# Two transformer stacks on one core: where the softmax division of attention is applied, and which engine rounds the latent tiles

**Trace summary.** One profiled execution on the slowest core, in us unless ns is written; L12 is line 12 of the kernel. 1 busy time (PEld: TensorE's weight loads), 2 busy tenths in 40 slices (PEclk: granted clock), 3 DMA queues, 4 the chain that ended last, 5 costly groups with the idle time before them and its releaser, 6 DMA issues.

```text
span 3389.6 us, 47920 instructions
## 1 busy us (share of the span) xinstructions
PE 3334.5 (98%) x18368; PEld 2740.6 (81%) x18368; DVE 2094.2 (62%) x2991; ACT 1541.7 (45%) x2418; POOL 2007.8 (59%) x2336
## 2 busy tenths in 40 slices
PE   9999999999999999999999999999999999999999
PEld 8888868888888888758888886788788877888887
DVE  5556776644764477876645678326766685238667
ACT  4334554333533355575333547434444566334444
POOL 6555655555655557754665558555655676546664
PEclk9999999999999999999999999999999999999999
DMA  5223303233232412202332220123222210332321
GB/s 175 81 86 120 104 26 120 80 112 112 81 106 87 136 61 94 84 2 85 125 112 100 81 87 23 61 90 125 100 100 87 92 60 14 98 114 88 111 100 62
DMA packets 89267, 303.42 MB, mean 90 GB/s; under 512 B 10448, under 2 KB 15056, under 8 KB 88656
## 3 DMA queue, kind: packets, MB, share of 16 engines
q1 hardware_dynamic: 86928, 298.27, 26.0%
q10 hardware_dynamic: 2112, 2.10, 0.2%
HBM read 296.13 MB, written 2.10 MB: 88 GB/s over the span
## 4 chain that ended last, share of the span: by engine, by line
PE 44%; DVE 10%; issue 2%; POOL 1%; ACT 1%; DMA 0%; DVEq 0%; ACTq 0%; POOLq 0%
PE bank L426 8%; PE bank L427 8%; PE bank L428 8%; PE bank L983 3%; PE bank L985 3%; PE bank L984 3%; PE bank L1324 1%; DVE red L1347 1%; PE scores L1270 1%; PE bank L2437 1%; PE bank L1289 1%; PE bank L2438 1%; PE bank L2439 1%; POOL extra_lo L415 1%; DVE sqsum L584 1%
## 5 line engine op out<-in xcount | busy, mean ns | idle before, releaser
L415 POOL TENSOR_TENSOR w_lo<-w_raw,w_hi 128x256 fp32r<-128x256 f32 x1754 | 1380.2, 822 | 1048.8 <-ACT w_hi L388 798.4
L426 PE MATMUL bank<-xh,w_hi 128*128 128x512 f32 x2544 | 994.2, 391 | 4.1 <-issue 1.5
L428 PE MATMUL bank<-xh,w_lo 128*128 128x512 f32 x2544 | 988.6, 389 | 0.0
L427 PE MATMUL bank<-xl,w_hi 128*128 128x512 f32 x2544 | 988.4, 389 | 0.0
L388 ACT ACTIVATE w_hi<-w_raw 128x1024 fp32r<-128x1024 f32 (+2 forms) x485 | 498.9, 1039 | 672.4 <-DMA w_raw<-in_ffn_up 272.1
L426 PEld LDWEIGHTS bank<-xh,w_hi 128*128 128x128 f32 x2544 | 477.8, 188 | 103.8 <-issue 3.2
L428 PEld LDWEIGHTS bank<-xh,w_lo 128*128 128x128 f32 x2544 | 477.6, 188 | 99.8
L427 PEld LDWEIGHTS bank<-xl,w_hi 128*128 128x128 f32 x2544 | 477.9, 188 | 96.7 <-issue 0.5
L1106 DVE TENSOR_TENSOR y_tok<-y_tok,bank 128x512 f32<-128x512 f32 x232 | 157.5, 685 | 224.0 <-PE bank L985 224.0
L415 POOL TENSOR_TENSOR extra_lo<-extra_raw,w_hi 128x256 fp32r<-128x256 f32 x208 | 187.1, 932 | 138.9 <-ACT w_hi L388 119.4
L1140 DVE TENSOR_TENSOR work<-bank,sqsum 128x512 f32<-128x512 f32 x88 | 60.7, 690 | 268.1 <-PE bank L428 268.1
(11 more groups left out here) (460 smaller groups left out, 6170.9 us busy)
## 6 DMA issues: line engine op xcount, KB each, us to landing
w_raw<-in_ffn_up SPq DMA_DIRECT2D x176, 512.0 KB, 3.5
w_raw<-in_b_ffn_up SPq DMA_DIRECT2D x64, 512.0 KB, 3.6
extra_raw<-in_ffn_down SPq DMA_DIRECT2D x52, 512.0 KB, 4.5
w_raw<-in_b_gates SPq DMA_DIRECT2D x48, 512.0 KB, 3.5
extra_raw<-in_b_ffn_down SPq DMA_DIRECT2D x40, 512.0 KB, 4.6
w_raw<-in_od_in SPq DMA_DIRECT2D x33, 512.0 KB, 3.6
w_raw<-in_b_in SPq DMA_DIRECT2D x24, 512.0 KB, 3.8
w_raw<-in_ffn_down SPq DMA_DIRECT2D x20, 512.0 KB, 3.5
```

Source lines behind the costliest of these rows:

```text
L415: ins = pool.tensor_tensor(lo_of(g, part), raw_of(g, part), hi_of(g, part).bitcast(F32), ALU.subtract)
L426: pe.matmul(out, wh, hi, start=first, stop=False)
L427: pe.matmul(out, wh, lo, start=False, stop=False)
L428: return pe.matmul(out, wl, hi, start=False, stop=last)
```

**Timings so far.**

- time, median of 3 runs (lowest to highest): 3391.56 us (3388.77 to 3391.95)
- the profiled execution: its own time, its span: 3391.45 us, 3389.6 us
- granted TensorE clock, mean: 0.998
- busy: PE, PEld, DVE, ACT, POOL: 98%, 81%, 62%, 45%, 59%
- scaling of probabilities on POOL (L1416): 88 instructions, 151.3 us busy, 1721 ns each
- row maximum on DVE (L1347): 88 instructions, 97.8 us busy, 1111 ns each

**Computes.**

```python
def windowed_gqa(q, k, v, sink):
    ...
    m = jnp.maximum(jnp.max(s, axis=-1, keepdims=True), sk)
    p = jnp.exp(s - m)
    denom = jnp.sum(p, axis=-1, keepdims=True) + jnp.exp(sk - m)
    o = jnp.einsum('bnhgqk,bnkhd->bnqhgd', (p / denom).astype(v.dtype), vw)
    return o.reshape(b, S, ATTN_Q_HEADS * HEAD_DIM)

def blocked_attention(q, k, v, scale):
    ...
        sc = jnp.einsum('bqhgd,bkhd->bhgqk', qblk, k).astype(jnp.float32) * scale
        p = jax.nn.softmax(sc, axis=-1).astype(v.dtype)
        return jnp.einsum('bhgqk,bkhd->bqhgd', p, v)

def token_mixer(...):
    ...
    ya = blocked_attention(qa, ka, va, 1.0 / math.sqrt(GQA_HEAD_DIM))
    ...
    yb = blocked_attention(qb, kb, vb, 1.0 / math.sqrt(MLA_QK_DIM))
    gates = jax.nn.sigmoid((gl + b_gate).astype(jnp.float32)).astype(u.dtype)
    g_a, g_b = gates[..., :D_MODEL], gates[..., D_MODEL:]
    merged = g_a * (ya @ w_branch_a) + g_b * (yb @ w_branch_b)
    return merged @ w_o
```

**Modification.** POOL no longer scales the probabilities: PE turns the raw exponentials and multiplies them with the values. The inverted sums of a pair of heads gather in an SBUF tile (128 queries x 2 heads x 4 blocks of queries). When a pair's four units are through, SP stores that tile to a DRAM buffer as two rows of 512 (4-byte elements), waits for the store, and loads each row back broadcast over 64 partitions. DVE multiplies the finished PSUM bank by that tile into SBUF, ACT rounds the product, and POOL (for the last pair DVE) makes the rest. In the token mixers the eight latent and three rope roundings move from ACT to POOL. SP does all this after it has queued the first six gate blocks (in the even mixer, the first six output blocks), and queues the others behind it.

```diff
+        inverse = sb("inverse", [P, 2, 2, 4])
+        norm_a = sb("norm_a", [P, S])
+        inverse_rows = nc.dram_tensor("inverse_rows", (2, 2, S), F32, kind="Internal").ap()
...
@@ -1277,7 +1285,7 @@
                         mm.then_inc(scores_ready, 1)
                 if 0 <= s - BEHIND < n:
                     u, g = units[s - BEHIND], c.units + s - BEHIND
-                    pe.wait_ge(probs_scaled, g + 1)
+                    pe.wait_ge(probs_ready, g + 1)
                     if u["rows"]:
                         if g:
                             pe.wait_ge(copied_a, g)
@@ -1315,7 +1323,7 @@
                     pe.wait_ge(copied_b, g + 1)
                     hd = c.heads + u["head"]
                     if u["n"] == 0 and hd >= 2:
-                        pe.wait_ge(head_split, hd - 1)
+                        pe.wait_ge(head_normed, hd - 1)
                     if s - BEHIND - 1 in ready:
                         pe.wait_ge(*ready[s - BEHIND - 1])
                     many = u["keys"] // P
@@ -1342,8 +1350,6 @@
                     u, g = units[s], c.units + s
                     r = red[:, g % 4, :]
                     dve.wait_ge(scores_ready, g + 1)
-                    if g >= 4:
-                        dve.wait_ge(probs_scaled, g - 3)
                     ch.link(dve.reduce_max(r[:, 0:2], scores[g % 2][:, :, 0:u["keys"]], mybir.AxisListType.X))
                     if u["nsink"] is not None:
                         ch.link(dve.scalar_tensor_tensor(out=r[:, 2:4], in0=r[:, 0:2], scalar=-u["scale"], in1=u["nsink"],
@@ -1360,7 +1366,10 @@
                     dve.wait_ge(probs_ready, g + 1)
                     if u["nsink"] is not None:
                         ch.link(dve.tensor_tensor(r[:, 4:6], r[:, 4:6], r[:, 6:8], ALU.add))
-                    dve.reciprocal(r[:, 8:10], r[:, 4:6]).then_inc(sums_inverted, 1)
+                    hd = c.heads + u["head"]
+                    if u["n"] == 0 and hd >= 2:
+                        dve.wait_ge(inverse_stored[hd % 2], 16 * (hd // 2))
+                    dve.reciprocal(inverse[:, hd % 2, :, u["n"]], r[:, 4:6]).then_inc(sums_inverted, 1)
                 if 0 <= s - BEHIND < n:
                     u, g = units[s - BEHIND], c.units + s - BEHIND
                     dve.wait_ge(turned_b, g + 1)
@@ -1370,13 +1379,17 @@
                 e = s - BEHIND - 2
                 if 0 <= e < n and units[e]["n"] == 3:
                     u, hd = units[e], c.heads + units[e]["head"]
-                    dve.wait_ge(head_rounded, hd + 1)
-                    dve.tensor_tensor(u["lo"], bank[HEADS[hd % 2]][:], u["hi"].bitcast(F32), ALU.subtract)\
-                       .then_inc(head_split, 1)
+                    dve.wait_ge(attended, c.units + e + 1)
+                    dve.wait_ge(inverse_spread[hd % 2], 32 * (hd // 2 + 1))
+                    dve.tensor_tensor(u["raw"], bank[HEADS[hd % 2]][:], u["norm"], ALU.mult).then_inc(head_normed, 1)
+                    if e == n - 1:
+                        dve.wait_ge(head_split, hd)
+                        dve.wait_ge(head_rounded, hd + 1)
+                        dve.tensor_tensor(u["lo"], u["raw"], u["hi"].bitcast(F32), ALU.subtract).then_inc(head_split, 1)
 
         def attend_act(act, c, units, turned, extra=()):
             n = len(units)
-            for s in range(n + BEHIND + 2):
+            for s in range(n + BEHIND + 3):
                 if 0 <= s - BEHIND < n:
                     u, g = units[s - BEHIND], c.units + s - BEHIND
                     act.wait_ge(turned_a, g + 1)
@@ -1399,22 +1412,43 @@
                     ins.then_inc(probs_ready, 1)
                 if s in extra:
                     extra[s]()
-                e = s - BEHIND - 1
+                e = s - BEHIND - 2
                 if 0 <= e < n and units[e]["n"] == 3:
-                    u, g, hd = units[e], c.units + e, c.heads + units[e]["head"]
-                    act.wait_ge(attended, g + 1)
-                    act.activation(u["hi"], bank[HEADS[hd % 2]][:], ACT.Copy).then_inc(head_rounded, 1)
+                    u, hd = units[e], c.heads + units[e]["head"]
+                    act.wait_ge(head_normed, hd + 1)
+                    act.activation(u["hi"], u["raw"], ACT.Copy).then_inc(head_rounded, 1)
 
         def attend_pool(pool, c, units, extra=()):
 
-            for s, u in enumerate(units):
-                g = c.units + s
+            for s in range(len(units) + BEHIND + 1):
                 if s in extra:
                     extra[s]()
-                pool.wait_ge(sums_inverted, g + 1)
-                p = pbuf[:, g % 4, :, 0:u["keys"]]
-                pool.tensor_tensor(p, p, red[:, g % 4, 8:10].unsqueeze(2).broadcast_to([P, 2, u["keys"]]), ALU.mult)\
-                    .then_inc(probs_scaled, 1)
+                e = s - BEHIND - 2
+                if 0 <= e < len(units) - 1 and units[e]["n"] == 3:
+                    u, hd = units[e], c.heads + units[e]["head"]
+                    pool.wait_ge(head_rounded, hd + 1)
+                    pool.tensor_tensor(u["lo"], u["raw"], u["hi"].bitcast(F32), ALU.subtract).then_inc(head_split, 1)
+
+        def attend_sp(sp, c, units):
+
+            for s, u in enumerate(units):
+                if u["n"] != 3:
+                    continue
+                hd = c.heads + u["head"]
+                h, nth = hd % 2, hd // 2 + 1
+                sp.wait_ge(sums_inverted, c.units + s + 1)
+                if nth > 1:
+                    sp.wait_ge(inverse_spread[h], 32 * (nth - 1))
+                sp.dma_start(inverse_rows[h].rearrange("s (n q) -> q s n", q=P), inverse[:, h], allow_slow_non_contiguous=True)\
+                  .then_inc(inverse_stored[h], 16)
+                sp.wait_ge(inverse_stored[h], 16 * nth)
+                if hd:
+                    sp.wait_ge(head_normed, hd - u["apart"])
+                if u["ropes"]:
+                    sp.wait_ge(rope_split, len(ROPES) * (c.at("tables") + 1))
+                for side in range(2):
+                    sp.dma_start(u["norm"][side * HD:(side + 1) * HD, :], inverse_rows[h, side:side + 1, :].to_broadcast([HD, S]))\
+                      .then_inc(inverse_spread[h], 16)
 
         def attend_end(c, units):
             c.units += len(units)
...
@@ -1437,7 +1471,8 @@
                         keys=(hi - lo + 1) * P, scale=HD ** -0.5, col=None, n=n, nsink=e_nsink[:, j, :],
                         masks=[((m - lo) * P, mask) for m, mask in ((n - 1, 0), (n + 1, 1)) if lo <= m <= hi],
                         v=[[e_v[:, keys, m * P + half.start:m * P + half.stop] for m in range(lo, hi + 1)] for half in halves],
-                        hi=m_hi[:, 2 + j, :], lo=m_lo[:, 2 + j, :]))
+                        ropes=0, norm=norm_a[:], apart=0,
+                        hi=m_hi[:, 2 + j, :], lo=m_lo[:, 2 + j, :], raw=m_raw[:, 2 + j, :]))
             return units
 
...
+                if j == 12 + RING:
+                    attend_sp(sp, c, even_units())
...
@@ -2253,7 +2290,7 @@
                          ropes=2 + j // 2, rows=True,
                          keys=S, scale=QK ** -0.5, col=None, n=n, nsink=None, masks=[],
                          v=[[b_vb[:, j, m * P + side * HD:m * P + (side + 1) * HD] for m in range(4)] for side in range(2)],
-                         hi=yb_hi[:, j, :], lo=yb_lo[:, j, :])
+                         norm=b_qr[:, 1, :] if j % 2 else norm_a[:], apart=min(j, 1), hi=yb_hi[:, j, :], lo=yb_lo[:, j, :], raw=yb_raw[:, j, :])
                     for first in (0, 2) for n in range(4) for j in (first, first + 1)]
 
         mix2_turned = [tmp, b_turned]
...
-            stream_sp(sp, g + 2, t["b_gates"][i], 3 * KD)
+            stream_sp(sp, g + 2, t["b_gates"][i], 3 * KD, RING, lambda: attend_sp(sp, c, grouped_units() + latent_units()))
...
@@ -2413,7 +2450,7 @@
 
             def gate():
                 if k.tiles % ACCS in HEADS:
-                    pe.wait_ge(head_split, c.heads + len(units) // 4 - 1)
+                    pe.wait_ge(head_normed, c.heads + len(units) // 4 - 1)
                 project(pe, k, k.tiles, [xs_of(xh, xl, KD)])
                 k.tiles += 1
...
@@ -2509,15 +2546,7 @@
                 round_grouped(act, q)
             k = c.copy()
 
-            def round_latent(j):
-                src, _, at, to = LATENTS[j]
-                act.activation(to, src[:, at, :], ACT.Copy).then_inc(latent_rounded, 1)
-            extra = {at: (lambda j=j: round_latent(j)) for j, at in enumerate(LATENT_AT)}
-
-            def round_rope(j):
-                act.activation(rope_hi[:, j, :], ROPES[j], ACT.Copy).then_inc(rope_rounded, 1)
-            extra.update({at: (lambda j=j: round_rope(j)) for j, at in enumerate(ROPE_AT)})
-            extra[0] = lambda at=g: round_ahead(act, at)
+            extra = {0: lambda at=g: round_ahead(act, at)}
             g += 1
             act.activation(red[:, 0, 11:12], meancol[:, 0:1], ACT.Exp)
```

(21 more changed lines are left out.)

**Forecast.** TensorE was taken as nearly full where the change acts, leaving a ceiling of 17 us; two thirds of it, about 11 us, was expected with the DRAM trip hidden. Predicted: 3381 us, range 3370 to 3400.

**Outcome.** The edit cost 3.5% of the run time.

| | before | changed |
|---|---|---|
| time, median (lowest to highest) | 3391.56 us (3388.77 to 3393.28) | 3510.57 us (3508.19 to 3516.06, four runs; median 3512.11 with the fifth) |
| ratio, 95% interval | 1 | 1.0354 (1.0338 to 1.0371) |
| profiled execution: own time, span | 3391.45, 3389.6 us | 3494.46, 3492.6 us |
| mean granted clock | 0.998 | 0.988 |
| busy: PE, DVE, ACT, POOL, us | 3334.5, 2094.2, 1541.7, 2007.8 | 3380.7, 2095.6, 1532.8, 1887.6 |

The kernel became 3.5% slower, 119 us.

A forecast was written before the change was run, and what follows sets the result against it.

The forecast's parts named there:

- the length of the store: Inverted sums' trip through DRAM: a guessed 5 us for the scattered store and 3 for the load, 8 to 9 together.
- The window: Between inversion and multiplication: four steps of about 2.5 us hide the trip of 8 to 9 us, with little to spare.
- The gate block: End of each mixer: a gate block on TensorE covers the longer tail; no size given.
- The adverse case: Store takes 10 us, VectorE waits 2 to 3 us at most of 22 pairs, about 3425 us; slower had chance 0.15.
- The gain of 11 us: Token mixers and even mixer: relieving POOL and ScalarE wins two thirds of the ceiling, about 11 us.
- ceiling of 17 us: TensorE's winnable idle time: about 7 and 6 us in the two token mixers, about 3.6 us in the even mixer.
- VectorE's short instructions: Behind the row maximum, shown as issue, 1.07 us in one place: taken as held up by POOL, so they should shorten.

The follow-up runs named there:

- the fifth: A further run of the unedited changed kernel, with TensorE's clock at about half from end to end: 5589.5 us, granted clock 0.554, left out.

**Why the prediction was wrong.**

**The main cause.** The change costs 119 us, and two edits account for it. When each pair's inverted sums were stored as 128 runs of 32 bytes rather than as 1024 elements of 4 bytes, with the rest as it was (the sums come back in another order, so the output is not usable), the kernel took 3416.2 us in place of 3510.6 (94.4 us). With the large tiles also put back by 64 bytes, it took 3393.8 us (22.4 us). What is left of the change then differs from the kernel before by 1.6 us, ratio 1.0005 (0.9996 to 1.0015). So the loss is the store of 4-byte elements, and behind it a tile of 64 bytes that moved all later tiles. With the tiles alone put back the kernel took 3493.7 us (3489.3 to 3503.4); as the unedited changed kernel took 3494.5 us in one execution and 3508.2 to 3516.1 in four, this run does not by itself give the size of the second part.

**The step that failed: the length of the store.** The forecast guessed 5 us for the scattered store and 3 for the load. In the changed kernel's trace the load went out 7.91 to 10.65 us after the store, and landed in a median of 3.6 us: a trip of some 14 us in place of 8 to 9. The guess had come from transfers of 64 to 128 KB that land in 1.8 to 2.6 us, which say nothing about 1024 pieces of 4 bytes. In runs of 32 bytes the same 4 KB landed in 1.4 us, so it is the cutting into pieces and not the round trip through DRAM that is dear. Whether their number or their size counts was not tried apart. The Trainium skill, "DMA: Bandwidth & Descriptors", section "Why a DMA increments its semaphore by 16 and not by 1", says that one descriptor moves one contiguous run of the last dimension. The traces agree: 19712 packets fewer, 22 stores times 896.

**The window was right for some pairs only.** The forecast gave the trip four steps of about 2.5 us, 10 us, which a trip of 14 us overruns. The window also fails to be one pair's own. The latent units end two pairs one after the other, SP handles them in series, and the next two pairs invert their first sums into the same tile at once. In that place of the changed kernel VectorE waited 4.14 and 4.24 us ahead of the inversion, and only then could the step go on:

```profile
2168.44 0.17 DVE L1362 TENSOR_SCALAR red<-red 128x2 f32<-128x2 f32 x1
2172.75 0.17 DVE L1372 RECIPROCAL inverse<-red 128x2 f32<-128x2 f32 x1 [4.14 <-DMA inverse_rows<-inverse]
...
2182.09 0.17 DVE L1372 RECIPROCAL inverse<-red 128x2 f32<-128x2 f32 x1 [4.24 <-DMA inverse_rows<-inverse]
```

**The gate block did not cover the end.** The forecast took the longer end of a mixer as hidden under TensorE's gate block. With the large tiles put back, 29 of the 102 us by which the changed kernel's profile was longer lay behind the last row maxima of the three stages, 8 to 10 us each. In the second token mixer a gate block itself stood still for 9.62 us (to 2963.16 us): its output bank was that of a finished pair, which VectorE multiplied only when that pair's load had landed (2962.37 to 2963.06 us).

**The adverse case was named, and priced too low.** The forecast said that a store of 10 us would bring 2 to 3 us of waiting at most of 22 pairs, and 3425 us. VectorE's waits for the trip were 15 of 4.8 us, 71.5 us in one profile, and 88.2 us in that with the large tiles put back. The price took too few us for each wait, and left out the ends of the stages and the clock: after one wait of 3.63 us sixteen matmuls took 1.98 us in place of 1.09, at a granted clock of 0.69.

**The gain of 11 us was not there.** The forecast held that relief of POOL and ScalarE would return two thirds of TensorE's idle time. (Its ceiling of 17 us took the token mixers as 85 and 77 us long; from the first to the last row maximum they are 93.0 and 93.8 us, which would make it some 19.) With the trip hidden and the tiles in place, POOL's busy time in the first token mixer's 97 us fell from 76.5 to 37.4 us, and the time did not fall. The chain of that kernel (longest pieces; start, us, what) still runs through row maxima, a piece called issue, and the matmuls with the values, again and again:

```profile
2083.30 1.14 DVE red L1353
2084.61 0.93 issue
2087.13 1.02 PE bank L1332 x16
2088.16 0.92 PE scores L1278 x4
2089.10 1.24 DVE red L1353
```

VectorE's busy time there stayed (74.6 and 75.1 us). In the kernel before, the scaling held TensorE up in only two places of the first token mixer (2040 to 2137 us; us in total, times, longest):

```profile
PEld bank L1289 <- POOL work L1416: 1.7, 2, 0.9
```

So of POOL's 1.9 us in each unit nearly all passed while the pipeline was busy elsewhere. The scaling, the roundings and the rests were not moved one at a time, so a small gain of one may hide a small loss of another.

**VectorE's short instructions did not shorten in sum.** The forecast took them to be held up by POOL, and to shorten without the scaling. The first half is so: before, a 128x2 instruction of VectorE beside a POOL instruction ended with it (2083.23 plus 1.28, and 2083.22 plus 1.28 us):

```profile
2083.22 1.28 POOL L2559 TENSOR_TENSOR rope_lo<-b_qr,rope_hi 128x512 fp32r<-128x512 f32 x1
2083.23 1.28 DVE L1353 TENSOR_TENSOR red<-red,stat 128x2 f32<-128x2 f32 x1
```

The Trainium skill, "SBUF — State Buffer", section "SBUF: two separate sides", calls the port pair that these two engines share an exclusive lock, held for a whole instruction, which a VectorE operation with two SBUF inputs needs against a GpSimd operation that reads SBUF. This pair of rows agrees. But the 64 short instructions behind the row maxima of the token mixers summed to 21.6 us before and 22.8 us with the short store and the tiles put back (count, sum, mean ns; before, then that kernel):

```profile
L1353 DVE TENSOR_TENSOR red<-red,stat 128x2 f32<-128x2 f32 x32 | 14.0, 438 | 1.1
...
L1356 DVE TENSOR_SCALAR red<-red 128x2 f32<-128x2 f32 x32 | 7.6, 237 | 1.1
```

```profile
L1359 DVE TENSOR_TENSOR red<-red,stat 128x2 f32<-128x2 f32 x32 | 11.8, 369 | 1.1
...
L1362 DVE TENSOR_SCALAR red<-red 128x2 f32<-128x2 f32 x32 | 11.0, 344 | 1.1
```

The second half failed, because the change gave POOL new work beside them. Of the 64, 17 took over 250 ns before and 16 with the short store and the tiles put back, and each of these 33 ended within 30 ns of the end of a POOL instruction. Before, ten of the 17 ended with a scaling; in the other kernel ten of the 16 ended with the new rest of a normalised pair, and four with a rounding that came from ScalarE. The piece called issue at 2084.61 us in the chain above is such a place:

```profile
2084.31 1.28 POOL L1430 TENSOR_TENSOR ya_lo<-ya_raw,ya_hi 128x512 fp32r<-128x512 f32 x1 [5.73 <-ACT ya_hi L1419]
2084.47 1.14 DVE L1359 TENSOR_TENSOR red<-red,stat 128x2 f32<-128x2 f32 x1
```

**What the forecast did not think of: the placement of the tiles.** It read every added line for its instructions and none for its bytes. The 64 bytes made TensorE slower in the whole program; the kernel before, with only 64 bytes put ahead of the same tiles, went from 3392.1 to 3410.6 us, ratio 1.0053 (1.0036 to 1.0070).

What stays open: with the short store and the tiles put back, each latent stretch is still 1.8 us longer than before. VectorE's tensor_scalar there took 3.4 us more in the two mixers together (7.6 to 11.0 us), which would fit, but that was not tried. The even mixer's stretch was 3.6 us longer in that profile; the granted clock near its start (440 to 450 us) was 0.66 in place of 0.83, and what made it lower is not shown.

**What to carry to other kernels.**

Count a transfer's contiguous runs before its bytes, and put its whole trip, with what must wait behind it in the same queue and buffer, against the shortest window that any use of it has, the last one included. An engine that is busy beside the path is not on it: look for the place where its result is waited for, and price only that. A new small tile moves every tile allocated behind it, so compare matmul durations in code that was not touched before explaining a difference by the change.

**What the runs showed of the hardware.**

- 4 KB from SBUF to DRAM: 7.91 to 10.65 us until the load behind it went out, as 1024 elements of 4 bytes; 1.4 us to landing as 128 runs of 32 bytes.
- Matmuls that stream 512 columns from hidden tiles 64 bytes further on start 231 to 237 ns apart in the stretch of 630 to 660 us, in place of 226 to 227 ns. A move by 2048 bytes alone leaves the mean at 226.7 ns. What of the 64 bytes the engine minds was not tried further.
- POOL's copy of 128x512 elements to the rounded type took 0.61 us, less than half of its subtraction of the same size (1.28 us).
- VectorE instructions of 128x2 elements that took over 250 ns behind a row maximum of the token mixers, 33 in two profiles, all ended within 30 ns of a POOL instruction's end; the median of the tensor_scalar is 170 ns.
